# Transposes moved from TensorE to DMA in a hybrid encoder layer, and a second bank for its convolution

## The edit

Transposing DMAs, all issued on SP's queue, take the place of TensorE's transposes of the normalized rows (from tile 16 on, TX), q, k, the outputs of both mixers, x and B; the copies out of PSUM go with them. The output stage's transposes stay. x and B of a tile arrive in one transfer of 12 blocks (xB), which is issued once 12 blocks of the convolution are there, and the products of x with dt or with the decay are made in place in it. The convolution alternates between banks 2 and 4.

```diff
-    xcs = [ca([T, 16, 256], BF16) for _ in range(2)]
-    xdt = [ca([T, D], BF16) for _ in range(2)]
+    xcs = [ca([T, 2, 2048], BF16).rearrange("p j (b t) -> p j b t", b=16) for _ in range(2)]
+    xB = [ca([T, 12, T], BF16) for _ in range(2)]
     xdtd = [ca([T, D], BF16) for _ in range(2)]
-    Btm = [ca([T, 512], BF16) for _ in range(2)]
     sz = [ca([T, D], BF16) for _ in range(2)]
...
+    xdt = [xB[j][:, 0:8, :].rearrange("p b c -> p (b c)") for j in range(2)]
...
+    TX = NP // 2 // 2 * 2
+    def hn_ready(e, t):
+        if t < TX:
+            e.wait_ge(s("hnT"), t + 1)
+        else:
+            e.wait_ge(s(f"hnT{t % 2}"), 16 * ((t - TX) // 2 + 1))
+    def every_other(e, name, f):
+        e.wait_ge(s(f"{name}{f % 2}"), 16 * (f // 2 + 1))
     def w1(kc):
         return w1lo[:, kc, :] if kc < 4 else w1hi[:, kc - 4, :]
...
+            def x_transpose(t):
+                p, j = pair(t), slot(t)
+                sp.wait_ge(s("xn"), t + 1)
+                if p >= 2:
+                    sp.wait_ge(s(f"hn_out{p % 2}"), 16 * (p // 2))
+                    sp.wait_ge(s("proj"), blocks(2 * p - 3))
+                sp.dma_start_transpose(out=hnT[p % 2][:, :, j * T:(j + 1) * T], in_=xn[t % 2][:]).then_inc(s(f"hnT{t % 2}"), 16)
+            def q_transpose(t):
+                f = t - NP
+                sp.wait_ge(s("rot"), rot(t, "q", 1) + 1)
+                if f >= 1:
+                    sp.wait_ge(s("scores"), 2 * f)
+                    sp.wait_ge(s("qdT"), f)
+                sp.dma_start_transpose(out=qT[:], in_=qr[:]).then_inc(s(f"qT{f % 2}"), 16)
+            def k_transpose(t):
+                f = t - NP
+                sp.wait_ge(s("rot"), rot(t, "k", 1) + 1)
+                if f >= 1:
+                    sp.wait_ge(s("scores"), 2 * f)
+                sp.dma_start_transpose(out=kT[:], in_=kr[:]).then_inc(s(f"kT{f % 2}"), 16)
+            def y_transpose(f):
+                sp.wait_ge(s("yr"), 2 * f + 2)
+                if f >= 2:
+                    sp.wait_ge(s(f"yr_out{f % 2}"), 16 * (f // 2))
+                sp.dma_start_transpose(out=yT[f % 2].rearrange("p (h n) -> p h n", h=NH), in_=yr[:]).then_inc(s(f"yT{f % 2}"), 16)
             def yr_out(f):
-                sp.wait_ge(s("yT"), f + 1)
+                every_other(sp, "yT", f)
...
+                u = t + 1
                 if 3 <= t + 4 < NT:
                     x_in(t + 4)
+                if t - 1 >= NP:
+                    y_transpose(t - 1 - NP)
+                if NP <= u < NT:
+                    q_transpose(u)
                 if 1 <= t + 2 < NT and slot(t + 2) == 1:
                     hn_out(pair(t + 2))
                 if 2 <= t + 3 < NT:
                     ax_in(t + 3)
+                if NP <= u < NT:
+                    k_transpose(u)
                 if t - 1 >= NP:
                     yr_out(t - 1 - NP)
+                if TX <= t + 3 < NT:
+                    x_transpose(t + 3)
+            y_transpose(NF - 1)
...
+            def x_transpose_S(t):
+                g, j, f = pair(t), slot(t), t - NP
+                sp.wait_ge(s("xs"), 2 * units(g) + 12)
+                if f >= 2:
+                    sp.wait_ge(s("st_ps"), 2 * (NPP + f - 1))
+                    sp.wait_ge(s("y_own_ps"), 2 * (f - 1))
+                    sp.wait_ge(s("xdtd_f"), f - 1)
+                elif f >= 0:
+                    sp.wait_ge(s("st_ps"), 2 * NPP)
+                elif g >= 1:
+                    sp.wait_ge(s("st_ps"), 2 * g)
+                sp.dma_start_transpose(out=xB[j][:], in_=xcs[g % 2][:, j, 0:12, :].rearrange("p b t -> p (b t)")).then_inc(s(f"xB{j}"), 16)
+            def ys_transpose(f):
+                sp.wait_ge(s("ynb"), f + 1)
+                if f >= 2:
+                    sp.wait_ge(s(f"ys_out{f % 2}"), 16 * (f // 2))
+                sp.dma_start_transpose(out=ysT[f % 2].rearrange("p (k t) -> p k t", k=8), in_=ynb[:]).then_inc(s(f"ysT{f % 2}"), 16)
...
             for g in range(-1, NPP):
+                g2 = g + 1
                 if 2 <= g + 2 < NPAIR:
                     hS_in(g + 2)
+                x_transpose_S(2 * g2 - 1)
+                if g2 < NPP:
+                    x_transpose_S(2 * g2)
             for f in range(NF):
-                g = NPP + f // 2
+                t = NP + f
+                g = pair(t)
+                if t + 1 < NT and slot(t) == 0:
+                    x_transpose_S(t + 1)
+                if f >= 1:
+                    ys_transpose(f - 1)
+                if t + 1 < NT and slot(t) == 1:
+                    x_transpose_S(t + 1)
                 if f >= 1:
                     ys_out(f - 1)
...
-            def qk_transpose(t):
-                f = t - NP
-                pe.wait_ge(s("rot"), rot(t, "q", 1) + 1)
-                pe.wait_ge(s("hnT"), min(NT, t + 2))
-                if f >= 1:
-                    pe.wait_ge(s("yT"), f - 1)
-                featmajor(3, qr).then_inc(s("qT_ps"), 1)
-                pe.wait_ge(s("rot"), rot(t, "k", 1) + 1)
-                pe.wait_ge(s("S"), 2 * grp(t - 1) + 1)
-                featmajor(4, kr).then_inc(s("kT_ps"), 1)
...
             def conv(g, i):
                 n = units(g) + i
                 pe.wait_ge(s("halo"), n + 1)
-                if n >= 1:
-                    pe.wait_ge(s("xs"), 2 * n)
+                if n >= 2:
+                    pe.wait_ge(s("xs"), 2 * n - 2)
                 for j in range(2):
                     for tap in range(4):
-                        last = pe.matmul(bank(2)[:, j * 256:(j + 1) * 256], lhsT=diag[:, (2 * i + j) * 4 + tap, :], rhs=xc[n % 3][:, j, tap:tap + 256],
+                        last = pe.matmul(bank(2 + 2 * (n % 2))[:, j * 256:(j + 1) * 256], lhsT=diag[:, (2 * i + j) * 4 + tap, :], rhs=xc[n % 3][:, j, tap:tap + 256],
...
             def state_P(g):
-                pe.wait_ge(s("Btm_p"), g + 1)
+                for j in range(2):
+                    pe.wait_ge(s(f"xB{j}"), 16 * (g + 1))
                 pe.wait_ge(s("xdtd_p"), 2 * g + 2)
...
                 steps(g2)
                 unit(g2, 0)
-                if g >= 0:
-                    x_tokens(2 * g)
                 unit(g2, 1)
-                if g >= 0:
-                    B_tokens(g, (0, 1))
                 sums(g2)
                 conv(g2, 0)
...
-                    act.activation(out=xcs[g % 2][:, b, :], in_=bank(2)[:, j * 256:(j + 1) * 256], func=AF.Silu, bias=C("cb")[:, b:b + 1]).then_inc(s("xs"), 1)
+                    act.activation(out=xcs[g % 2][:, :, b, :], in_=hd(bank(2 + 2 * (n % 2))[:, j * 256:(j + 1) * 256], 2), func=AF.Silu, bias=C("cb")[:, b:b + 1]).then_inc(s("xs"), 1)
...
             def x_state_P(g, j):
-                dve.wait_ge(s("x_ps"), 2 * g + j + 1)
+                dve.wait_ge(s(f"xB{j}"), 16 * (g + 1))
                 dve.wait_ge(s("xw"), g + 1)
-                if g >= 1:
-                    dve.wait_ge(s("st_ps"), 2 * g)
-                dve.tensor_tensor(out=hd(xdtd[j][:], 16), in0=hd(bankb(4), 16),
+                dve.tensor_tensor(out=hd(xdt[j], 16), in0=hd(xdt[j], 16),
                                   in1=dtp[g % 2][:, 32 + 16 * j:48 + 16 * j].unsqueeze(2).to_broadcast([T, 16, 64]), op=ALU.mult).then_inc(s("xdtd_p"), 1)
...
```

More of the change, by code:

```diff
@@ L301, in hn_out @@
             def hn_out(p):
-                sp.wait_ge(s("hnT"), 2 * p + 1)
+                for t in (2 * p - 1, 2 * p):
+                    if t >= 0:
+                        hn_ready(sp, t)
                 sp.dma_start(out=hnT_d[p * T:(p + 1) * T, :], in_=hnT[p % 2].rearrange("p k t -> p (k t)")).then_inc(s(f"hn_out{p % 2}"), 16)
+            def x_transpose(t):
[23 more added lines that the diff above has]
+                sp.dma_start_transpose(out=yT[f % 2].rearrange("p (h n) -> p h n", h=NH), in_=yr[:]).then_inc(s(f"yT{f % 2}"), 16)
             def yr_out(f):
-                sp.wait_ge(s("yT"), f + 1)
+                every_other(sp, "yT", f)
                 sp.dma_start(out=yrT_d[f * T:(f + 1) * T, :], in_=yT[f % 2][:]).then_inc(s(f"yr_out{f % 2}"), 16)
@@ L344, in hS_in @@
                 sp.dma_start(out=hS[g % 2].rearrange("p k t -> p (k t)"), in_=hnT_d[g * T:(g + 1) * T, :]).then_inc(s(f"hS_in{g % 2}"), 16)
+            def x_transpose_S(t):
[15 more added lines that the diff above has]
+                sp.dma_start_transpose(out=ysT[f % 2].rearrange("p (k t) -> p k t", k=8), in_=ynb[:]).then_inc(s(f"ysT{f % 2}"), 16)
             def ys_out(f):
-                sp.wait_ge(s("ysT"), f + 1)
+                every_other(sp, "ysT", f)
                 sp.dma_start(out=ysT_d[f * T:(f + 1) * T, :], in_=ysT[f % 2][:]).then_inc(s(f"ys_out{f % 2}"), 16)
@@ L360, in _ @@
                     hS_in(g + 2)
+            ys_transpose(NF - 1)
             ys_out(NF - 1)
@@ L492, in _ @@
                     if t >= NP:
-                        pool.wait_ge(s("qT_ps"), t - NP + 1)
+                        every_other(pool, "qT", t - NP)
                     rope_sum(u, "q", 0)
@@ L497, in _ @@
```

(99 more changed lines are left out.)

44 lines of the change are left out of this document (removed).

## The computation

```python
hn = _rmsnorm(h, norm1_w)
q, k, v, g, z, xbc, dt_raw = _split_cols(hn @ w_in)            # x, B, C = xbc after the convolution
y_ret = retention(rope(q), rope(k), v) -> per-head norm * silu(g)     # 8 heads of 128, recurrent state
y_ssd = ssd(silu(conv4(xbc) + b), softplus(dt), a) -> norm(. * silu(z))  # 16 heads of 64, state 128
h = h + concat(y_ret, y_ssd) @ w_out
h = h + relu(rmsnorm(h) @ w_ff1)**2 @ w_ff2
out = _rmsnorm(h, final_norm_w)
```

## Where the time went without the edit

| | |
|---|---|
| time, median of 3 | 3212.3 us |
| profiled execution, its time and span | 3211.01 us, 3209.5 us (the slowest of 8 cores) |
| busy: TensorE / its weight loads | 2981.2 us (93%) / 1990.2 us (62%) |
| busy: VectorE / ScalarE / GpSimd | 1295.8 us (40%) / 1325.5 us (41%) / 1103.1 us (34%) |
| granted TensorE clock, mean | 0.98 |
| chain of waits that ended last | TensorE 82%, ScalarE 7%, DMA 6% |
| 400 to 840 us (stage R) | TensorE busy 437.45 of 440 us, GpSimd 341.75, VectorE 323.57, ScalarE 207.78, DMA share 0.21 |
| 1110 to 2060 us (stage S) | TensorE busy 858.36 of 950 us, ScalarE 570.90, VectorE 427.64, DMA share 0.15 |

### Profiler output for the unedited kernel

One profiled execution on the slowest core, in us unless ns is written; L12 is line 12 of the kernel. 1 busy time (PEld: TensorE's weight loads), 2 busy tenths in 40 slices (PEclk: granted clock), 3 DMA queues, 4 the chain that ended last, 5 costly groups with the idle time before them and its releaser, 6 DMA issues.

```text
span 3209.5 us, 66254 instructions; the slowest of 8 cores (3195.3 to 3209.5 us)
## 1 busy us (share of the span) xinstructions
PE 2981.2 (93%) x23080; PEld 1990.2 (62%) x23080; DVE 1295.8 (40%) x2022; ACT 1325.5 (41%) x2402; POOL 1103.1 (34%) x1438
## 2 busy tenths in 40 slices
PE   4999999999979999999999996689799999999998
PEld 2455555555568788777777774334466667676765
DVE  4355777767612222455555443122212222122211
ACT  2344544454445555666666664123222212121221
POOL 4777777777622221344444444101000000000000
PEclk9999999999989999999999997899899999999999
DMA  8933212222121320000000001998501111111100
GB/s 162 210 123 115 70 62 71 61 78 65 41 56 42 67 54 21 21 22 25 28 27 25 28 18 43 227 259 254 172 34 59 41 40 60 40 60 40 60 34 27
DMA packets 86575, 236.14 MB, mean 74 GB/s; under 512 B 9584, under 2 KB 17904, under 8 KB 86256
## 3 DMA queue, kind: packets, MB, share of 16 engines
q1 hardware_dynamic: 70128, 196.22, 18.5%
q0 software_dynamic: 16128, 35.69, 7.1%
HBM read 191.53 MB, written 76.02 MB: 83 GB/s over the span
## 4 chain that ended last, share of the span: by engine, by line
PE 82%; ACT 7%; DMA 6%; issue 2%; DVE 1%; POOL 1%; SPq 0%; ACTq 0%; DVEq 0%; POOLq 0%
PE ps L688 19%; PE ps L1096 14%; PE ps L1112 14%; PE ps L821 8%; PE ps L841 7%; PE ps L1078 5%; PE ps L830 3%; PE ps L647 3%; DMA hm_scr<-arena 2%; ACT L1242 2%; ACT arena L1242 2%; DMA arena<-xin 1%; DMA arena<-ysT_scr 1%; PE ps L861 1%; PE ps L741 1%
## 5 line engine op out<-in xcount | busy, mean ns | idle before, releaser
L688 PE MATMUL ps<-arena 128*128 128x512 bf16 x3104 | 697.7, 381 | 27.4 <-DVE arena L1388 23.1
L688 PEld LDWEIGHTS ps<-arena 128*128 128x128 bf16 x3104 | 298.4, 98 | 370.5 <-issue 40.9
L1096 PE MATMUL ps<-arena 128*128 128x256 bf16 x4096 | 451.1, 273 | 11.8 <-DMA arena<-hT_scr 11.8
L452 POOL TENSOR_SCALAR st<-st 128x1 f32<-128x1 f32 (+2 forms) x193 | 44.6, 231 | 1204.7 <-ACT arena L1370 878.0
L1112 PE MATMUL ps<-arena 128*128 128x512 bf16 x2048 | 444.6, 379 | 0.0
L821 PE MATMUL ps<-arena 128*128 128x256 bf16 x3680 | 442.2, 274 | 0.0
L1096 PEld LDWEIGHTS ps<-arena 128*128 128x128 bf16 x4096 | 401.4, 98 | 62.2 <-issue 12.0
L821 PEld LDWEIGHTS ps<-arena 128*128 128x128 bf16 x3680 | 357.3, 98 | 51.4
L1378 ACT ACTIVATE arena<-ps 128x512 bf16<-128x512 f32 x256 | 152.9, 597 | 480.7 <-PE ps L1096 477.7
L1112 PEld LDWEIGHTS ps<-arena 128*128 128x128 bf16 x2048 | 200.4, 98 | 238.2
L477 POOL TENSOR_TENSOR arena<-arena 128x512 bf16<-128x512 f32 x194 | 244.4, 1273 | 177.4 <-DVE arena L1417 176.3
(11 more groups left out here) (138 smaller groups left out, 3950.0 us busy)
## 6 DMA issues: line engine op xcount, KB each, us to landing
arena<-xin SPq DMA_DIRECT2D x97, 512.0 KB, 5.5
hnT_scr<-arena SPq DMA_DIRECT2D x33, 512.0 KB, 2.7
arena<-hnT_scr SPq DMA_DIRECT2D x33, 512.0 KB, 3.2
hm_scr<-arena SPq DMA_DIRECT2D x32, 512.0 KB, 7.0
arena<-hm_scr SPq DMA_DIRECT2D x32, 512.0 KB, 5.9
out<-arena SPq DMA_DIRECT2D x32, 512.0 KB, 2.7
arena<-aux SPq DMA_DIRECT2D x65, 128.0 KB, 3.1
arena<-w_in POOLq DMA_DIRECT2D x32, 256.0 KB, 14.8
```

The lines of the kernel that those rows point to most:

```text
L688: last = pe.matmul(bank(n % 3), lhsT=hnT[pair(t) % 2][:, kc, j:j + T], rhs=wR[:, kc, c0:c0 + 512], start=(kc == 0), stop=(kc == 7))
L1096: last = pe.matmul(bank(k % 4)[:, j * 256:(j + 1) * 256], lhsT=w1(kc)[:, c0:c0 + T], rhs=hTC[p % 2][:, kc, :], start=(kc == 0), stop=(kc = ...
```

## On the chip

Run time stayed within half a per cent, up by 0.45%.

The kernel after takes 3226.72 us (median of 5; before 3211.91 on the same chip), a ratio of 1.0045, 95% interval [1.003, 1.0061]: slower by about 15 us, where some 105 us less were forecast.

The account below looks back on a forecast made before the run. The prediction took TensorE to bound the kernel (busy 437 of 440 us from 400 to 840 us) and summed 3212 - 210 + 105 to about 3107 us. It predicted 3105 us, range 2990 to 3300 us.

Parts of the forecast that it names:

- 105 lost: Whole kernel: 90 us of stalls in the prefix pairs, 15 us for GpSimd nearly full in retention tiles and longer stage ends.
- The path: Whole kernel: TensorE bounds it, so work leaving its queue in the two mixer stages counts nearly in full without new waits.
- the gain: Mixer stages: 170 us of removed transposes plus most of 43.8 us of convolution waits, together about 210 us.
- The stall of a pair: Scan stage's 17 prefix pairs: TensorE stalls 5 to 6 us a pair, about 90 us.
- the estimate: Prefix pairs: SiLU, two transposes in a row and the products take 9 to 11 us; TensorE has about 4.4 us between.
- The gain of the transposes: TensorE, mixer stages: 1416 row transposes save 107 us, those of x and B 40 and 22 us; 170 us in all.
- The convolution's second bank: Convolution: the second bank removes most of the 43.8 us of waiting on ScalarE's SiLU.
- Retention and full scan tiles: Retention stage: rotated q and k have most of a tile's time to land, nothing waits; full scan tiles have slack too.
- the 3 to 6 us assumed: Some 240 transposing DMAs: each takes 3 to 6 us; plain 256 KB moves land in 2.0 to 5.5 us.
- the feared case: Transposes take 12 us or more and queue; prefix pairs wait 20 us, retention tiles 5; some 3500 us (slower over 2%: 0.22).

## Afterwards

### Why the prediction was wrong

The forecast was 105 us faster (210 us gained, 105 lost); measured were 15 us slower. The path was right: that TensorE would stall in the 17 prefix pairs of the scan stage, and why, was said beforehand. What failed are terms of the sum: the gain (210 us forecast, some 139 by the traces and runs) and the price of a prefix pair, in which the weight loads beside the transposes and the clock were put at nothing (90 us forecast, 127 us of waits and at least some 29 us of clock found).

- **Main cause: x and B came late, and VectorE's order passed that on to TensorE.** The 17 prefix pairs of the scan stage went from 398.2 to 526.3 us. The transposes of a pair start only after its twelfth convolution block, and VectorE multiplies the transposed x by the decay before it makes the step sizes for which TensorE's cumulative sums wait. That wait, nil before, was 126.7 us in 17 pairs. With VectorE's step sizes put ahead of the products, and nothing else changed, the span was 3108.1 us (0.968 of the time before) in place of 3224.6 (1.0045); with x transposed at the eighth block, apart from B, it was 3075.3 us (0.958). Transposes by DMA were thus no loss in themselves.
- **The stall of a pair was put at 5 to 6 us (90 us in all); the waits came to 126.7 us, 7.5 a pair.** The sum had no term for other transfers on the DMA engines. In the five pairs without weight loads this held: the first transpose of 384 KB landed 3.8 to 3.9 us after its issue, and TensorE waited 4.2 to 5.6 us. In the other twelve GpSimd's queue had issued two loads of later weights some 2 us earlier; there the first transpose landed after 4.9 to 6.7 us (loads of 256 KB) or 8.0 to 9.7 us (512 KB), and TensorE waited 6.6 to 8.1 or 9.5 to 11.1 us. At the pace of the quiet pairs the twelve would have cost 36 to 39 us less, as an estimate. This is read from the pairs of one execution, alike on all eight cores; no run moved the loads, so their part is not shown by an experiment. That the quiet pairs fit is in part luck: the estimate had SiLU, two transposes and two products in series, 9 to 11 us. In the trace one transpose and one product stand in the path; in place of the second ones come ScalarE's softplus, with a table load, some 2 us, and the step sizes behind it. A pair without loads took 9.2 us from its last convolution to the sums.
- **The price of the clock was left out.** Before the change the prefix pairs ran at a granted clock of 0.99; after, at 0.85: behind each of the 17 waits, 4.2 to 11.1 us without work, TensorE came back at the lower of its two levels (1.2 for 2.4 GHz, a granted clock of 0.5), and a unit's 16 matmuls took 3.53 in place of 1.91 us. With 7 us of useless matmuls in each wait the clock was 0.98, and these pairs took 29 us less. Wait and clock, some 127 + 29 us, less what the removed transposes gave these pairs, about 22 us (24 transposes, 1.3 us a pair), come to 134 us, near the 128 us lost. The 29 us are a lower bound, since in the five pairs with the shortest waits the added matmuls outlast the wait.
- **The gain of the transposes was summed from busy time: 170 us.** A group's busy time counts the overlap of pipelined matmuls. What eight transposes cost is the distance to the next matmul, as two lines of the timeline before show:

```profile
560.46 0.61 PE L647 MATMUL ps<-cstb_sb,arena 128*128 128x128 bf16 x8
...
560.90 0.61 PE L711 MATMUL ps<-arena 128*128 128x128 bf16 x8
```

  0.44 us in place of the 0.61 that the busy column has. 2204 transposes, in groups of eight, are then 121 us, not 170.
- **The convolution's second bank was put at 40 us; it gave 18.** With the convolution back in one bank the kernel took 3242.1 us of span against 3224.6, and all of it came from the full tiles (20.8 us); in the prefix pairs the wait for the step sizes set the length either way.
- **Retention and full scan tiles went as said.** No wait for transposes was forecast there, and TensorE's direct waits for a transposing DMA come to 0.5 us: the retention stage gained 52.8 us and the full tiles 58.2 us. The transposing DMAs landed in 3.2 us at the median, within the 3 to 6 us assumed, and the feared case (12 us or more for a transpose, and every tile waiting) did not come; the slowest took 9.7 us.

Put together, the four sizes (transposes 121 for 170, second bank 18 for 40, waits 127 for 90, clock 29 for none) make up some 137 us; forecast and result lie 120 us apart, and the rest is not accounted for.

The Trainium skill (page "DMA: Bandwidth & Descriptors", section "Latency and other measured facts") gives a DMA transpose 261 GB/s with a non-contiguous middle dimension, measured on one kernel; for 256 KB that would be, as an estimate, 1.0 us of transfer. The trace has 2.7 us from issue to landing at the least, 1.23 us of it issue, so that what a wait sees here is not set by that rate alone.

### What to carry to other kernels

When a producer is moved to a slower path, follow not only its direct consumer: look at everything that stands behind that consumer in the same engine's order, and let what the bottleneck waits for go first. Price a DMA by what else is in flight when it starts: here TensorE waited some 5 us a pair where no weights were being loaded, and 7 to 11 us where they were. Cost work that leaves a pipelined engine by the distance between starts on its timeline, not by its busy time. Here every wait of 4 to 11 us also cost what TensorE did at half rate afterwards, and a second gain in the same stage (the second bank) was worth nothing in the prefix pairs while that wait set their length.

### What was not expected of the hardware

- Two transposing DMAs in a row did not hold each other up; they landed later when loads of weights were in flight. A transpose of 256 KB is issued in 1.23 us and lands in 2.7 us at the quickest (medians of 2.7 to 3.5 us by line); of those with 384 KB the quickest landed in 3.7 us and the median in 4.0. Two of 384 KB in a row, with no weight load in flight, landed 3.9 and 5.6 us after the first was issued, the second thus 4.0 us after its own issue. With two loads of 512 KB from GpSimd's queue in flight the two took up to 8.9 us to issue, and the slowest landed in 9.7 us.
- Transposing DMAs are made of small packets: 243 transposes raised the packets of SP's queue from 70,128 to 360,528 (some 1,195 each) and its share of the 16 engines' time from 18.5% to 31.2%, while most plain transfers landed about as fast as before (the load from xin 5.7 us, before 5.5; the store of the normalized rows is an exception, 4.0 us, before 2.7).
- VectorE's product on transposed x slows down beside GpSimd. In the run with x transposed early, the same instruction took 1.23 us alone and 2.87 us while GpSimd multiplied its state (timeline, start us and us):

```profile
962.61 1.23 DVE L1542 TENSOR_TENSOR arena<-arena 128x1024 bf16<-128x1024 bf16 x1 [9.19 <-DMA arena<-arena]
...
967.61 1.89 POOL L658 TENSOR_TENSOR arena<-arena 128x1024 f32<-128x1024 f32 x1
967.72 2.87 DVE L1542 TENSOR_TENSOR arena<-arena 128x1024 bf16<-128x1024 bf16 x1 [3.78 <-DMA arena<-arena]
```

  The difference, 1.64 us, is about what GpSimd's instruction had left, 1.78 us. The Trainium skill (page "SBUF — State Buffer", section "SBUF: two separate sides") says that the two engines share a port pair which one instruction holds to its end while the other blocks; this pair of lines agrees. In the run with the step sizes put ahead of the products six more of these products met GpSimd's multiply and took 1.59 to 2.64 us; like the one shown, each ended 1.1 us after GpSimd's instruction did.
